# Constant matrix products in TensorE's stops, and top-k rounds behind a VectorE read

**Profile.** One profiled execution on the slowest core, in us unless ns is written; L12 is line 12 of the kernel. 1 busy time (PEld: TensorE's weight loads), 2 busy tenths in 40 slices (PEclk: granted clock), 3 DMA queues, 4 the chain that ended last, 5 costly groups with the idle time before them and its releaser, 6 DMA issues.

```text
span 664.7 us, 8381 instructions; the slowest of 8 cores (661.1 to 664.7 us)
## 1 busy us (share of the span) xinstructions
PE 629.1 (95%) x3140; PEld 517.0 (78%) x3140; DVE 513.0 (77%) x665; ACT 387.5 (58%) x479; POOL 147.1 (22%) x69
## 2 busy tenths in 40 slices
PE   5889899999999999999999999998999997999996
PEld 4778768888868887788778776886888875788885
DVE  1598559578787887867976798788977579999996
ACT  6765554554472546443440778677455755788884
POOL 0002241157464656546510100000100001000000
PEclk9999899999999999999999999999999999899999
DMA  8995230135534334615340599696375499699991
GB/s 242 335 342 175 75 92 35 33 98 150 164 99 156 107 116 159 187 35 174 97 142 1 157 293 333 200 294 203 127 214 175 147 332 339 205 317 340 328 330 69
DMA packets 32738, 123.20 MB, mean 185 GB/s; under 512 B 3637, under 2 KB 4149, under 8 KB 31418
## 3 DMA queue, kind: packets, MB, share of 16 engines
q1 hardware_dynamic: 32698, 122.67, 58.0%
HBM read 122.13 MB, written 0.52 MB: 185 GB/s over the span
## 4 chain that ended last, share of the span: by engine, by line
PE 65%; DVE 20%; ACT 6%; DMA 4%; issue 4%; POOL 1%; SPq 1%; DVEq 0%; ACTq 0%; POOLq 0%
PE ps L691 62%; DVE ada L1354 3%; DMA x_tm<-x_rows 2%; DVE part_lo L613 2%; DVE conv L1465 2%; PE ps L855 2%; DVE score L1441 1%; DVE h_parts L1388 1%; DVE top L1439 1%; DMA ring<-w_units 1%; DVE conv L1467 1%; DVE low_extra L613 1%; DMA ada_in_t<-ada_rest 1%; ACT part_hi L1089 1%; POOL ada_sum L644 1%
## 5 line engine op out<-in xcount | busy, mean ns | idle before, releaser
L691 PE MATMUL ps<-h_parts,xw_hi 128*128 128x512 f32 (+1 forms) x704 | 185.9, 385 | 1.9 <-DVE dt L1429 1.9
L1089 ACT CAST part_hi<-ring 128x1024 fp32r<-128x1024 f32 x134 | 138.8, 1052 | 30.4 <-PE ps L691 28.6
L691 PEld LDWEIGHTS ps<-h_parts,xw_hi 128*128 128x128 f32 x704 | 129.0, 190 | 26.0 <-issue 2.1
L691 PE MATMUL ps<-h_parts,xw_lo 128*128 128x512 f32 (+1 forms) x352 | 107.9, 380 | 0.0
L1465 DVE SCALAR_TENSOR_TENSOR conv<-ps,vec_sb,conv 128x1023 f32<-128x1023 f32 (+2 forms) x48 | 54.0, 1126 | 53.1 <-ACT conv L1173 52.3
L613 DVE TENSOR_TENSOR part_lo<-ring,part_hi 128x1024 fp32r<-128x1024 f32 x68 | 85.6, 1283 | 11.7 <-ACT part_hi L1089 10.5
L633 POOL TENSOR_TENSOR xw_lo<-xw_raw,xw_hi 128x1024 fp32r<-128x1024 f32 x24 | 57.5, 2396 | 145.7 <-ACT xw_hi L1073 145.7
L613 DVE TENSOR_TENSOR low_extra<-ring,part_hi 128x1024 fp32r<-128x1024 f32 x67 | 79.5, 1217 | 5.9 <-ACT part_hi L1089 5.1
L644 POOL TENSOR_TENSOR ada_sum<-ada_sum,ada_in_t 128x1024 f32<-128x1024 f32 x28 | 68.2, 2437 | 54.0 <-ACT ada_in_t L1079 52.4
L691 PEld LDWEIGHTS ps<-h_parts,xw_lo 128*128 128x128 f32 x352 | 66.5, 189 | 12.8
L1173 ACT ACTIVATE conv<-ps,vec_sb 128x1024 f32<-128x1024 f32 (+1 forms) x24 | 23.7, 986 | 59.1 <-PE ps L691 59.1
(11 more groups left out here) (287 smaller groups left out, 1239.4 us busy)
## 6 DMA issues: line engine op xcount, KB each, us to landing
ring<-w_units SPq DMA_DIRECT2D x140, 512.0 KB, 7.8
ada_in_t<-ada_rest SPq DMA_DIRECT2D x32, 512.0 KB, 4.0
xw_raw<-w_conv SPq DMA_DIRECT2D x24, 512.0 KB, 5.2
ada<-ada SPq DMA_DIRECT2D x8, 1024.0 KB, 27.2
x_tm<-x_rows SPq DMA_DIRECT2D x8, 512.0 KB, 9.2
small_raw<-w_small SPq DMA_DIRECT2D x2, 720.0 KB, 22.3
w_uk_sb<-w_uk_t SPq DMA_DIRECT2D x1, 1024.0 KB, 9.8
w_uv_sb<-w_uv_r SPq DMA_DIRECT2D x1, 1024.0 KB, 9.4
```

Of the source, the lines that this page charges most:

```text
L691: return nc.tensor.matmul(o, a, b, start=start, stop=stop)
L1089: nc.scalar.copy(part_hi[n % PARTS][:, :, :], ring_of(n)[:, :, :]).then_inc(unit_rounded, 1)
```

**Starting point.**

- time, median of 3 runs: 666.41 us (665.91 to 666.42)
- profiled execution: its own time, and its span on the slowest core: 666.44 us, 664.7 us
- TensorE busy, of the span: 629.1 us (95%)
- VectorE / ScalarE busy: 513.0 / 387.5 us
- share of the chain of waits: TensorE / VectorE: 65% / 20%
- TensorE's stop ahead of the first `H2` transposes: 0.75 us
- granted clock, 561 to 562 us / 562 to 563 / 569 to 570 / 570 to 580: 1.00 / 0.95 / 0.63 / 1.00

**Reference program.**

```python
def reference(x, c, ...):
    mod = silu(c) @ ada_w + ada_b
    sh_m, sc_m, gt_m, sh_f, sc_f, gt_f = jnp.split(mod, 6, axis=-1)
    h = rms_norm(x, norm_g[0]) * (1 + sc_m) + sh_m
    y = hybrid_mixer(h, ...)          # sparse attention with top-k of 256 keys, beside a Mamba-2 mixer
    x = x + gt_m * rms_norm(y, norm_g[1])
    h = rms_norm(x, norm_g[2]) * (1 + sc_f) + sh_f      # the second norm and the second modulation
    y = jnp.square(jax.nn.relu(h @ w_up)) @ w_down
    return x + gt_f * rms_norm(y, norm_g[3])
```

**Change tried.** Three runs of products of two constant tiles, of 3, 5 and 8, are put on TensorE's queue in step `H2`: ahead of the first transposes, ahead of the product with the diagonal, and behind it. They write a PSUM bank that nothing reads before the second `UP` step overwrites it. On VectorE the top-k instructions of units 13 and 19 go behind the `MF` step that follows each of them; their number is the same.

```diff
+WARM_BANK = prod_bank(("UP", 1))
+WARM = (3, 5, 8)
...
-TOPK_STEPS = [s for s in ORDER if s[0] == "U" and 4 <= s[1] < UNITS - 2]
+TOPK_STEPS = [s for s in ORDER if s[0] == "U" and 4 <= s[1] < UNITS - 2 and s[1] not in (13, 19) or s[0] == "MF"]
...
+            def fill(n):
+
+                for _ in range(n):
+                    mm(ps[:, WARM_BANK, 0:P], ones, ident, start=True, stop=True)
...
                     if i == 0:
                         turn_banks(step)
+                        prod_free(PROD["UP", 1, 0])
+                        fill(WARM[0])
                     pe.wait_ge(x1_ready, i + 1)
                     for k in range(4):
                         ins = nc.tensor.transpose(ps[:, 6 + i, k * P:(k + 1) * P], x1[:, (4 * i + k) * P:(4 * i + k + 1) * P], ident)
                     ins.then_inc(turned, 1)
                     if i == 1:
+                        fill(WARM[1])
                         pe.wait_ge(diag_ready, 1)
                         mm(ps[:, ROOT_BANK, 0:P], ones, diag, start=True, stop=True).then_inc(roots_spread, 1)
+                        fill(WARM[2])
```

**Effect.** Run time went down by 0.67%.

The kernel takes 662.34 us (median of 4 runs, 661.30 to 663.16) against 666.41 us before (4 runs): a ratio of 0.9933, with a 95% interval of 0.9919 to 0.9948, or 3.5 to 5.4 us less.

The account below looks back on a forecast made before the run. The prediction took TensorE to bound the kernel, busy for 95% of the span. Moved top-k rounds and constant products gave 666.4 - 1.8 - 2.1 = 662.5 us, range 661.7 to 665.1.

Parts of the forecast that it names:

- The step on the moved instructions: Both group heads: with the modulation reading ahead of top-k, TensorE's 0.92 and 0.96 us stops vanish; 1.88 us, 1.8 counted.
- One step on the moved instructions: Group heads: VectorE finishes the moved top-k rounds before the next convolution arrives, so nothing is pushed back; no separate size.
- The step on the clock: Second norm into first up-projection: full clock makes 3.6 us of products take 1.8; diagonal product saves 0.3; gain 2.1 us.
- The fills fitted: Second norm: fills of five and eight take 1.2 and 2.0 us against stops of 1.17 and 2.31, almost nothing to spare.
- The case for a slower kernel: Second norm: clock falls anyway, fills take 2.4 and 3.9 us, up-projection 3.0 us later; 667.5 us; chance of slower 0.04.
- TensorE's gain comes back nearly whole: Whole kernel: a closed idle stretch of TensorE returns nearly whole, unless a weight or VectorE result is late behind it.

**Why the prediction was right, and where its terms were off.**

The forecast was 662.5 us, and 662.34 was measured. It had two gains: 1.8 us from reading the modulation columns ahead of the top-k instructions, and 2.1 us from TensorE's clock. Both came, by the mechanisms named. That the sum hit within 0.2 us is luck in part: in the stretches the two gains are 2.5 and 2.2 us, 0.8 more than forecast, and the time shows 0.6 less than the stretches.

**The main cause is two gains that do not depend on each other.** With the top-k instructions moved and no constant products, the two heads shorten from 13.96 and 14.02 us to 12.89 and 12.88, and the kernel takes 0.9944 of the time before (0.9926 to 0.9962). With the constant products and the top-k instructions left in place, the heads keep their stops, the granted clock stays at 1.00, and the first up-projection shortens from 8.04 us to 5.75, at 0.9964 of the time (0.9951 to 0.9977).

**The step on the moved instructions held; its size was too small.** It said that TensorE's stops of 0.92 and 0.96 us ahead of the segment product vanish, and counted 1.8 us; the stretches gave 2.47. A stop is counted from the end of the last product. But full-speed products of 512 columns overlap: each is busy 0.39 us, and the next starts 0.23 after it. The stop therefore also costs the 0.16 us of lost overlap, and 0.92 + 0.16 is the 1.08 by which the first head shortened. Of a further 0.1 us in the stretch behind each head, 0.08 is the product behind the restart: it starts 0.31 us after the first (252.45 and 252.76 us on the profiled core before), and 0.23 us after it without the stop.

**One step on the moved instructions missed, without a price.** It said that VectorE would be done with them before the next convolution arrives, so that nothing is pushed back. That held at the first head, where VectorE stands idle for 2.70 us ahead of the convolution (2.54 before). At the second it did not: the convolution's VectorE part starts 15.9 us behind the columns product on all eight cores, against 14.3 before, while ScalarE's part ahead of it ends at 14.2 in both. One small VectorE instruction, between the reading and the moved top-k instructions, took 1.9 us longer; without that the moved ones would have been done at 14.1, by an estimate from these rows. Before, then after:

```profile
326.99 0.17 DVE L1565 SCALAR_TENSOR_TENSOR gain<-mod,vec_sb 128x8 f32<-128x8 f32 x1
```

```profile
322.27 2.39 POOL L635 TENSOR_TENSOR xw_lo<-xw_raw,xw_hi 128x1024 fp32r<-128x1024 f32 x1
...
322.63 2.06 DVE L1576 SCALAR_TENSOR_TENSOR gain<-mod,vec_sb 128x8 f32<-128x8 f32 x1
```

It now runs beside a GpSimd instruction and ends 0.02 to 0.03 us after it; that it waits for it is likely, not shown. TensorE paid nothing: the stretch behind this head took 45.70 us, against 45.80 before.

**The step on the clock held, with both of its terms mis-sized.** It took 3.6 us of products at half speed, worth 1.8 us, from the profiled core; and 0.3 us from the diagonal product, which took 0.80 us there. The profiled core was a special case: before the change, on the seven others, the diagonal product was not slowed (2.80 us from it to the up-projection, as after, and 3.10 on the profiled core). On six of them the clock fell not in the stop of 1.17 us but in that of 2.31, and on one just behind it. As the fall came later, more of the low clock lay in the up-projection: on one of the two cores that lost most the clock was low from 563.0 to 569.8 us with the first product at 563.7, on the profiled core from 562.9 to 569.7 with it at 566.0. From that product to the first relu those six took 7.97 to 8.58 us and the seventh 7.35, against 7.46 on the profiled core. So on most cores the 0.3 us was not to be had, and the 1.8 was 2.31 in the median: 8.04 us before, 5.73 after. That the two terms together, 2.1 us, came near the 2.2 of the whole chain (2.31 less the 0.09 below) is luck: one was too large by about what the other was too small.

**The fills fitted, as the step said.** It had almost nothing to spare; the last stop kept 0.52 us, and with the first two fills the diagonal product came 0.09 us later behind the first transposes. The case for a slower kernel, that the clock falls all the same and the fills run at half speed, did not come with the whole change on any core. Its 3.0 us does not follow from its own terms, which give (2.4 - 1.17) + (3.9 - 2.31) = 2.8. It came in part where only the last fill stood: three of eight cores lost the clock ahead of it or within 0.1 us of its start, the eight products took up to 3.5 us, and the up-projection began 0.75 us late.

**That TensorE's gain comes back nearly whole held too.** From the first relu to the end the span takes 91.16 us before and after, though the DMA engines are busy throughout most of it. The stretches add up to 4.7 us, the time gained 4.1 (3.5 to 5.4). The cores reach the first head within 234.5 to 238.5 us before and 234.2 to 239.1 after, and the slowest sets the time; that scatter is larger than the difference.

**What to carry to other kernels.**

When an engine waits for a small read, look at what stands ahead of that read in the reader's queue: work whose result nobody wants soon can go behind it, without changing its amount. A stop on TensorE can cost what follows at half clock as well as itself: the chain of 0.75, 1.17 and 2.31 us did so on all eight cores here, the stops of 0.92 and 0.96 us at the heads on none. A stop that cannot be shortened can be filled with products on constants, sized to end just before the awaited data; the one that mattered most here is the long one ahead of dense work. And read a clock loss on all cores, since the profiled one may not be typical.

**What the hardware showed that was not expected.**

The granted clock of these stretches has two levels, 0.50 and 1.00 (1.2 and 2.4 GHz); the windows between them, such as 0.56 or 0.95, are those in which it changes. The Trainium skill, "TensorE: Matmul & The Clock Gate", section "Part 1: The HAM clock gate", says the same of the levels, and that the number of slow products varies from run to run for one kernel. The traces agree on the levels, and they show such a variation between the eight cores of one execution: 7.35 to 8.58 us for one and the same step, which takes 5.73 at full clock.

Cores with the same instructions and the same stops do not all lose the clock. With the last stop of 2.31 us left open and the two before it filled, five of eight cores fell to 0.50 and three stayed at 1.00. Only one of the five fell in the stop itself; the others fell up to 1.4 us behind its end, with the up-projection already running. With the earlier stops of 0.75 and 1.17 us open and the last one filled, three of eight fell, from 0.2 us ahead of the diagonal product to 0.4 us behind its start. And a fallen clock came back during constant products: on a core that had fallen by 559 us, it was at 1.00 by 563 after 3.2 us of them, and the up-projection's first two products took 0.48 and 0.40 us there, as at full clock.

A VectorE instruction on 128x8 values took 2.05 to 2.08 us where it started beside a GpSimd instruction, and ended 0.02 to 0.03 us after that one, on every core of the four runs with the top-k instructions moved; with GpSimd idle beside it, on every core of the two other runs, it took 0.17.
